# Opening projection weights loaded, split and partly multiplied inside the head of a hybrid block, with the head's small loads issued by ScalarE

## The chip, the cores and the metric

The kernel runs on one core of one Trainium2 chip. The core has five engines that run their own instruction streams: TensorE (PE, with its weight loads shown as PEld), VectorE (DVE), ScalarE (ACT), GpSimd (POOL) and SyncE (SP, which here only issues transfers). The metric is the device time of one execution in microseconds (us); lower is better. Three executions of the kernel before took 2016.12 to 2018.7 us, with a median of 2018.15.

## The reference

One layer of a streaming encoder over 512 tokens of width 1024. What matters here is its beginning. A conditioning vector gives six vectors of shifts, scales and gates; the input is normalised and modulated; and one wide projection follows.

```python
ada = (jax.nn.silu(c) @ w_ada[l] + b_ada[l])[:, None, :]
shift1, scale1, gate1, shift2, scale2, gate2 = jnp.split(ada, ADA_PARTS, axis=-1)
h = rms_norm(x, g_pre_mix[l]) * (1.0 + scale1) + shift1
proj = h @ w_in          # the first 2048 columns (m_qk) come first in the kernel
m_qk = jax.nn.silu(causal_depthwise_conv(m_qk, conv_w, conv_b))
```

Behind it come an mLSTM branch, a differential attention branch, their merge, and a sub-layer that retrieves experts (some 1170 of the 2011 us).

## The kernel before

All matrix products are made from split operands: an f32 value is the sum of a rounded part (`hi`, type fp32r) and a residue (`lo`), and a product is the three matmuls hi·hi, hi·lo and lo·hi. The names of the split weights are `whi` and `wlo`; those of the split, modulated input, transposed to 8 channel blocks of 128 by 512 tokens, are `h_hi` and `h_lo` (`hi` and `lo` inside the head).

The program is a row of blocks. Each block has one stream for each engine, and all engines meet at a barrier between two blocks, so nothing of a block is issued before the last instruction of the one ahead of it has ended.

**The head** (`head_block`) loads small rows (biases, gains, `c`, the convolution's weights, the lambda vectors), the input `x`, eight groups of `w_ada` (256 columns each, 1 MB) and, last, the first two groups of `w_in` into `con_raw`, all from SP. It then works in four pairs of groups, `(0,4) (1,5) (2,6) (3,7)`, called pair 0 to pair 3. Of each pair PE multiplies the first group (`dot_columns`, 8 matmuls that show as 16 records) and DVE the second (`ada_columns`, 8 instructions); PE transposes two channel blocks of x (`turn`) and turns the sums into columns (`turn_columns`); DVE makes shift and scale (`con_ada`, `con_scale_a`); ACT modulates the two channel blocks from PSUM into `head_h` and `con_h_hi`; and DVE subtracts (`low`) to get `con_h_lo`, one pair later. ACT also takes an exponential for lambda behind pair 2 (L320), which needs its function table loaded.

**The first projection** (`project_block`, tag `proj_m`) goes through groups of 256 columns of `w_in`. A group of the first section (kind "T", 8 groups) is two units of 128 columns; a unit is 8 channel blocks times 3 matmuls, 24 in all, into one of four PSUM banks. For each unit DVE computes the causal convolution straight from the bank (L686 once, L691 three times) and frees it; ACT applies silu. The weights of a group n are split ahead: DVE rounds (`whi`, L561), POOL subtracts (`wlo`, L488), PE waits for `wlo`. The rounding of group n+1 stands in DVE's stream ahead of the convolutions of group n:

```python
o = 1 - s
eng.wait_ge(landed[o], base + 16 * (gb // 2 + it + s + 1))
wait(eng, units, first)
...
op = eng.tensor_copy(whi[o][:], raw[o][:])
```

The first group is split in the projection block itself, in four parts of two channel blocks, rounding and residue both by DVE (L579, L581), and its unit 0 is multiplied part by part. The second group, and every later one, goes the ordinary way. I number the groups of the projection 0, 1, 2, ... and its units 0, 1, 2, ...; group 2 begins with unit 4.

Of the kernel before, what the change touches and what calls it, by code (L numbers as in the profile page):

```python
# [19 lines left out]
ALU = mybir.AluOpType  # L20
# [59 lines left out]
HBUF = 4  # L80

# [61 lines left out]
def head_block(nc, con, slots, A, x_src, hi, lo):  # L143
# [6 lines left out]
    with Alloc(nc, "head") as al:  # L150
# [12 lines left out]
        ps_t = al.ps("ps_t", [P, 512])  # L163
        ps_row = [al.ps(f"ps_row{i}", [P, 512]) for i in range(2)]
        ps_u = ps_l = ps_t
        ps_ada = al.ps("ps_ada", [P, 512])
        ps = [al.ps(f"ps{i}", [P, T]) for i in range(4)]
# [11 lines left out]
                     "row_kept"))  # L179
        in_turn = [g for g in order if g in by_pe]  # L180
        row_turned = [order.index(g) + 1 for g in in_turn]
        block = al.block()

        @block.sync
        def _(sp):
            def rows(dst, r, src, n, sem):
                sp.dma_start(dst[r:r + n, :], src.rearrange("(r p) -> r p", p=P)).then_inc(sem, 16)

            rows(rows_a, R_BADA, A["b_ada"][0], 48, rows_in)
            rows(rows_a, R_GPREMIX, A["g_pre_mix"][0], 8, rows_in)  # L190
            rows(rows_a, R_GPOSTMIX, A["g_post_mix"][0], 8, rows_in)
            rows(rows_a, R_GPREFFN, A["g_pre_ffn"][0], 8, rows_in)
            rows(rows_a, R_GPOSTFFN, A["g_post_ffn"][0], 8, rows_in)
            rows(rows_a, R_CONVB, A["conv_b"][0], 16, rows_in)
            rows(rows_a, R_C, A["c"][0], 8, rows_in)
            for t in range(NT):
                sp.dma_start(x[:, t], x_src[t * P:(t + 1) * P, :]).then_inc(x_in[t // 2], 16)
            rows(rows_b, R_CONVW, A["conv_w"][0].rearrange("w c -> (w c)"), 64, rows_b_in)
            rows(rows_b, R_MGAIN, A["m_head_gain"][0], 8, rows_b_in)
            rows(rows_b, R_DGAIN, A["d_head_gain"][0], 8, rows_b_in)  # L200
            for n, name in enumerate(("lam_q1", "lam_q2", "lam_k1", "lam_k2")):
                sp.dma_start(con.lam_cols[:, n:n + 1], A[name].rearrange("a p -> p a")).then_inc(lam_in, 16)

            for n in range(2):
                sp.dma_start(con.gate_bias[:, n:n + 1],
                             A["b_if"][:, n * HEADS:(n + 1) * HEADS].rearrange("a h -> h a")).then_inc(lam_in, 16)
            for g in order[:-2]:
                sp.dma_start(raw[:, g], A["w_ada"][g].rearrange("p (k n) -> p k n", k=KD)).then_inc(landed[g], 16)
# [24 lines left out]
        def _(pe):  # L233
# [40 lines left out]
            for p, pair in enumerate(pairs_of):  # L274
# [14 lines left out]
                for g in pair:  # L289
                    turn_columns(g)  # L290
# [2156 lines left out]
```

## Time and profile before

| | |
|---|---|
| three executions | 2016.12, 2018.15, 2018.7 us |
| span of the profiled execution, first to last instruction | 2011.3 us |
| PE busy | 1937.0 us, 96% |
| DVE busy | 1489.4 us, 74% |
| ACT, POOL busy | 719.0 and 481.5 us |
| head, up to DVE's last subtraction | 0 to 45.56 us |
| PE's first projection product | 47.10 us |

The span is the time between the first and the last instruction of one profiled execution; the device time of an execution also holds what lies around it. The profile gives no separate device time for the profiled execution, so the span is set against the median of the three: 2018.15 − 2011.3 = 6.85 us lie outside the span.

### The profile page before, as it was taken

The page shows a single profiled execution, that of the slowest core. Times are in us where ns is not written, and L with a number is a line of the kernel's source. Part 1 is how long each engine was busy: PE and PEld are TensorE (multiplying, and loading weights), DVE is VectorE, ACT ScalarE, POOL GpSimd, SP SyncE. Part 2 cuts the span into 40 slices and gives each one's busy share as a digit, 9 for nine tenths or more (in the row PEclk, how much of TensorE's full clock was granted, in tenths as well). Part 3 has the DMA queues.
Part 4 walks back from the last instruction along what each step waited for, and adds up shares of the span by engine and source line. Part 5 has one row for each costly group of instructions (what it writes and reads, how often), then busy time and mean ns, then how long its engine had stood idle before and what let it go on. Part 6 is the DMA issues. An engine that isn't in the chain of part 4 may idle for free.

```text
span 2011.3 us, 27895 instructions
## 1 busy us (share of the span) xinstructions
PE 1937.0 (96%) x10341; PEld 1714.5 (85%) x10341; DVE 1489.4 (74%) x2727; ACT 719.0 (36%) x1324; POOL 481.5 (24%) x240
## 2 busy tenths in 40 slices
PE   5999998999999989999999999999999999999998
PEld 3889776889877888899999999999988888888886
DVE  5677445364475545787889999997689889899895
ACT  4110234010252243344443444444444444444443
POOL 0443202343213113100111521111222323332221
PEclk9999999999999999999999999999999999999999
DMA  6335511354212422257767688888999999999993
GB/s 253 105 106 182 172 54 48 106 191 147 63 43 73 158 80 88 72 173 255 234 225 241 231 318 297 299 296 300 412 395 401 401 400 398 400 398 401 400 375 115
DMA packets 212642, 467.99 MB, mean 233 GB/s; under 512 B 13576, under 2 KB 157120, under 8 KB 193344
## 3 DMA queue, kind: packets, MB, share of 16 engines
q1 hardware_dynamic: 194112, 332.54, 47.6%
q0 software_dynamic: 18432, 134.23, 16.9%
q8 instruction: 51, 0.84, 0.2%
q14 instruction: 47, 0.39, 0.1%
HBM read 412.19 MB, written 54.53 MB: 232 GB/s over the span
## 4 chain that ended last, share of the span: by engine, by line
PE 52%; DVE 2%; DMA 2%; ACT 1%; issue 0%; POOLq 0%; POOL 0%; SPq 0%; ACTq 0%; DVEq 0%
PE xin_out L2038 26%; PE xin_ps_u L1994 22%; PE xin_out L2016 4%; DMA con_raw<-in_expert_u 2%; DVE in_ulo L2156 1%; ACT in_uhi L2067 0%; DVE experts_rows L1787 0%; DVE experts_acc L1806 0%; DVE over_s_stage L2170 0%; ACT L2109 0%; ACT over_v_vhi L2074 0%; DVE over_v_vlo L2305 0%; POOLq L95 0%; POOL xin_x L2147 0%; DVE over_s_stage L2253 0%
## 5 line engine op out<-in xcount | busy, mean ns | idle before, releaser
L1780 POOL DMA_INDIRECT experts_rows<-in_expert_rows,experts_idx x128 | 247.3, 1932 | 873.2 <-DVE experts_acc L1806 738.4
L1994 PE MATMUL xin_ps_u<-con_h_hi,in_uhi 128*128 128x384 f32 x1024 | 349.0, 341 | 9.4 <-DVE in_ulo L2156 7.2
L1994 PE MATMUL xin_ps_u<-con_h_hi,in_ulo 128*128 128x384 f32 x1024 | 343.3, 335 | 0.0
L1994 PE MATMUL xin_ps_u<-con_h_lo,in_uhi 128*128 128x384 f32 x1024 | 343.3, 335 | 0.0
L2038 PE MATMUL xin_out<-over_v_vhi,xin_whi 128*128 128x512 f32 x768 | 239.1, 390 | 2.1 <-DVE xin_wlo L2307 2.0
L2038 PE MATMUL xin_out<-over_v_vhi,xin_wlo 128*128 128x512 f32 x768 | 238.8, 390 | 0.0
L2038 PE MATMUL xin_out<-over_v_vlo,xin_whi 128*128 128x512 f32 x768 | 238.5, 390 | 0.0
L2156 DVE TENSOR_TENSOR in_ulo<-con_raw,in_uhi 128x1024 fp32r<-128x1024 f32 x127 | 155.5, 1224 | 78.3 <-ACT in_uhi L2067 75.9
L488 POOL TENSOR_TENSOR weights_wlo<-con_raw,weights_whi 128x2048 fp32r<-128x2048 f32 x32 | 147.5, 4609 | 251.9 <-DVE weights_whi L561 251.9
L1994 PEld LDWEIGHTS xin_ps_u<-con_h_hi,in_uhi 128*128 128x128 f32 x1024 | 193.1, 189 | 13.7 <-DVE in_ulo L2156 11.1
L1994 PEld LDWEIGHTS xin_ps_u<-con_h_lo,in_uhi 128*128 128x128 f32 x1024 | 193.2, 189 | 0.0
L1994 PEld LDWEIGHTS xin_ps_u<-con_h_hi,in_ulo 128*128 128x128 f32 x1024 | 192.7, 188 | 0.0
L2038 PEld LDWEIGHTS xin_out<-over_v_vhi,xin_whi 128*128 128x128 f32 x768 | 144.0, 188 | 33.4 <-DVE over_v_vlo L2305 2.7
L2074 ACT ACTIVATE over_v_vhi<-con_raw 128x1024 fp32r<-128x1024 f32 x128 | 135.0, 1055 | 103.8 <-DMA con_raw<-in_expert_v 88.6
L2092 ACT ACTIVATE in_act<-xin_ps_u 128x384 f32<-128x384 f32 x128 | 62.9, 491 | 300.2 <-PE xin_ps_u L1994 300.2
L2038 PEld LDWEIGHTS xin_out<-over_v_vhi,xin_wlo 128*128 128x128 f32 x768 | 144.3, 188 | 29.9
L2038 PEld LDWEIGHTS xin_out<-over_v_vlo,xin_whi 128*128 128x128 f32 x768 | 144.3, 188 | 29.7
L2305 DVE TENSOR_TENSOR over_v_vlo<-con_raw,over_v_vhi 128x1024 fp32r<-128x1024 f32 x128 | 156.4, 1222 | 9.1 <-ACT over_v_vhi L2074 8.8
L1806 DVE SCALAR_TENSOR_TENSOR experts_acc<-experts_rows,experts_coef,experts_acc 128x1024 f32<-128x1024 f32 x127 | 162.8, 1282 | 0.1
L1787 DVE SCALAR_TENSOR_TENSOR experts_rows<-experts_rows,con_h 128x1024 f32<-128x1024 f32 x128 | 156.3, 1221 | 0.1
L2067 ACT ACTIVATE in_uhi<-con_raw 128x1024 fp32r<-128x1024 f32 x127 | 133.9, 1054 | 9.3 <-DMA con_raw<-in_expert_u 9.0
L2076 ACT ACTIVATE xin_whi<-xin_wt 128x384 fp32r<-128x384 f32 x128 | 67.2, 525 | 177.7 <-DVE xin_wt L2302 177.2
(344 smaller groups left out, 3742.4 us busy)
## 6 DMA issues: line engine op xcount, KB each, us to landing
con_raw<-in_expert_u SPq DMA_DIRECT2D x128, 512.0 KB, 4.7
con_raw<-in_expert_v SPq DMA_DIRECT2D x128, 512.0 KB, 12.0
con_raw<-in_w_in SPq DMA_DIRECT2D x38, 1024.0 KB, 6.0
act_scratch<-in_act SPq DMA_DIRECT2D x128, 192.0 KB, 2.4
experts_hot<-act_scratch SPq DMA_DIRECT2D x128, 192.0 KB, 11.8
gate_scratch<-in_stage SPq DMA_DIRECT2D x12, 1024.0 KB, 7.1
gate_scratch<-over_s_stage SPq DMA_DIRECT2D x12, 1024.0 KB, 7.7
experts_hot<-gate_scratch SPq DMA_DIRECT2D x16, 768.0 KB, 14.1
```

The source lines that it names most:

```text
L488: pool.tensor_tensor(wlo[s][:], raw[s][:], as_f32(whi[s][:]), ALU.subtract).then_inc(w_lo, 1)
L1780: pool.indirect_dma_start(out=self.rows[:, r % ROWS, :], out_offset=None, in_=table, in_offset=at).then_inc(self.row_in[r % ROWS], 16)
L1787: dve.scalar_tensor_tensor(out=u, in0=u, scalar=1.0, in1=h0, op0=ALU.mult, op1=ALU.mult, accum_out=self.dots[:, r:r + 1]).then_inc(self.do ...
L1806: dve.scalar_tensor_tensor(out=self.acc[:], in0=v, scalar=self.coef[:, r:r + 1], in1=self.acc[:], op0=ALU.mult, op1=ALU.add).then_inc(self ...
L1994: mm = pe.matmul(ps_u[s % 2][:, 0:TD], a[s % 2][:, k, :], m[:, k, P:T], start=(i == 0), stop=(i == 3 * KD - 1))
L2016: mm = pe.matmul(ps_g[b][:, k, :], hot_j[q % 2][:, 4 * b + k, :], hot_i[q % 2][:, 4 * b + k, :], start=True, stop=True)
L2038: product = lambda s, t, h, w, m, **flags: pe.matmul(out[t][h][:], w[s][:, t * P:(t + 1) * P], m[s][:, h * 512:(h + 1) * 512], **flags)
L2067: act.activation(uhi[n % 2][:], cut_of[n % U_RING], ACT.Copy).then_inc(hi_done, 1)
L2074: act.activation(vhi[s][:], v[s], ACT.Copy).then_inc(vhi_done, 1)
L2076: act.activation(whi[s][:], wt[n % 2][:], ACT.Copy).then_inc(whi_done, 1)
L2156: dve.tensor_tensor(ulo[n % 2][:], cut_of[n % U_RING], as_f32(uhi[n % 2][:]), ALU.subtract).then_inc(lo_done, 1)
L2305: dve.tensor_tensor(vlo[s][:], v[s], as_f32(vhi[s][:]), ALU.subtract).then_inc(vlo_done, 1)
```

## The change

Five things are changed together.

1. The 16 small loads go from SP's stream to the top of ACT's stream, ahead of ACT's first activation. SP begins with `x`.
2. SP issues the two `w_in` groups ahead of the last pair's `w_ada` halves, not behind them.
3. The head splits both `w_in` groups whole: ACT rounds (`split_hi`, group 0 in pair 2, group 1 behind lambda's exponential) and DVE subtracts (`split_lo`, group 0 in pair 2 with the `low` of blocks 4 and 5 behind it, group 1 in pair 3 behind the scale). The split in four parts is gone from the projection block.
4. The head multiplies channel blocks 0 to 5 (of 8) of units 0 to 3: unit 0 ahead of pair 3's `dot_columns`, units 1 to 3 at the end of PE's stream. The four banks are handed on to the projection block, whose units 0 to 3 then multiply only channel blocks 6 and 7.
5. PSUM is laid out anew to have room for these banks: one `ps_row` in place of two, and some of the transposes in the banks.

```diff
+BEGUN, BEGUN_K = 4, 6
...
         @block.sync
         def _(sp):
-            def rows(dst, r, src, n, sem):
...
             for g in order[:-2]:
                 sp.dma_start(raw[:, g], A["w_ada"][g].rearrange("p (k n) -> p k n", k=KD)).then_inc(landed[g], 16)
+            slots.load_ahead(sp, w_group(A["w_in"][0], C_QK))
             for half, sems in enumerate(([landed[g] for g in order[-2:]], late)):
...
-            slots.load_ahead(sp, w_group(A["w_in"][0], C_QK))
...
+            def begin_unit(u):
+
+                s, c = divmod(u, 2)
+                if c == 0:
+                    pe.wait_ge(w_lo, s + 1)
+                if u == 0:
+                    pe.wait_ge(lam_exp, 1)
+                    pe.wait_ge(hi_done, 4)
+                for k in range(BEGUN_K):
+                    if u == 0 and k % 2 == 0:
+                        pe.wait_ge(lo_done, k + 2)
+                    cs = slice(c * P, (c + 1) * P)
+                    ops = ((slots.whi, hi), (slots.whi, lo), (slots.wlo, hi))
+                    for n, (a, m) in enumerate(ops):
+                        pe.matmul(bank[u][:], a[s][:, k, cs], m[:, k, :], start=(k == 0 and n == 0), stop=False)
...
+                if p == 3:
+                    begin_unit(0)
                 for g in pair:
                     if g in by_pe:
                         dot_columns(g)
...
+            for u in range(1, BEGUN):
+                begin_unit(u)
+
         @block.scalar
         def _(act):
+            rows(act, rows_a, R_C, A["c"][0], 8, rows_in)
+            rows(act, rows_a, R_BADA, A["b_ada"][0], 48, rows_in)
...
             act.wait_ge(cols_ready, 1)
...
+            def split_hi(s):
+                act.wait_ge(slots.landed[s], 16)
+                act.activation(slots.whi[s][:], slots.raw[s][:], ACT.Copy).then_inc(w_hi, 1)
...
+                if p == 2:
+                    split_hi(0)
                 act.wait_ge(scale_done, p + 1)
...
                     act.activation(esum[:], ps_l[:, 0:2], ACT.Exp).then_inc(lam_exp, 1)
+                    split_hi(1)
...
+            def split_lo(s):
+                dve.wait_ge(w_hi, s + 1)
+                dve.tensor_tensor(slots.wlo[s][:], slots.raw[s][:], as_f32(slots.whi[s][:]),
+                                  ALU.subtract).then_inc(w_lo, 1)
...
-                if p > 0:
+                if p in (1, 2):
                     for k in (2 * p - 2, 2 * p - 1):
                         low(k)
+                if p == 2:
+                    split_lo(0)
+                    for k in (4, 5):
+                        low(k)
+            split_lo(1)
...
-        before = 0 if split_first else 1
-        bank = [al.ps(f"bank{i}", [P, 512]) for i in range(4)]
-        part_hi, part_lo = al.sem("part_hi"), al.sem("part_lo")
+        before = 2 if begun else 1
+        home = [al.ps(f"bank{i}", [P, 512]) for i in range(4)]
+        bank = begun or home
...
+                            if begun and opening:
+
+                                ks = range(BEGUN_K, KD)
...
-                        if eng is nc.vector and (following or not last_group):
+                        ready = isinstance(it, int) and gb + 2 * it + s + 1 < before
+                        if eng is nc.vector and not ready and (following or not last_group):
```

**Order on DVE at the start of the projection block.** Before, from the block's branch on: four parts of group 0's split, then the rounding of group 1 (L561), then units 0 and 1's convolutions.

```order
L573 UNCONDITIONAL_BRANCH [waits barrier_Pool_Activation_PE_DVE_SP_release]
L579 CAST weights_whi<-con_raw 128x512 [waits con_landed0]
L581 TENSOR_TENSOR weights_wlo<-con_raw,weights_whi 128x512 [waits proj_m_part_hi]
...
L581 TENSOR_TENSOR weights_wlo<-con_raw,weights_whi 128x512 [waits proj_m_w_hi]
L561 CAST weights_whi<-con_raw 128x2048 [waits con_landed1]
L686 TENSOR_SCALAR proj_m_acc<-proj_m_bank,con_cols_b,con_cols_a 128x512 [waits proj_m_units]
```

Now the same place; the first rounding in the block is that of group 2, behind the convolutions of units 0 and 1.

```order
L612 UNCONDITIONAL_BRANCH [waits barrier_Pool_Activation_PE_DVE_SP_release]
L717 TENSOR_SCALAR proj_m_acc<-head_bank,con_cols_b,con_cols_a 128x512 [waits proj_m_units]
L722 SCALAR_TENSOR_TENSOR proj_m_acc<-head_bank,con_cols_b,proj_m_acc 128x511 [waits proj_m_conv]
L722 SCALAR_TENSOR_TENSOR proj_m_acc<-head_bank,con_cols_b,proj_m_acc 128x510 [waits proj_m_conv]
L722 SCALAR_TENSOR_TENSOR proj_m_acc<-head_bank,con_cols_b,proj_m_acc 128x509 [waits proj_m_conv]
L717 TENSOR_SCALAR proj_m_acc<-head_bank,con_cols_b,con_cols_a 128x512 [waits proj_m_units]
...
L600 CAST weights_whi<-con_raw 128x2048 [waits proj_m_units,con_landed0]
L717 TENSOR_SCALAR proj_m_acc<-head_bank,con_cols_b,con_cols_a 128x512 [waits proj_m_silu_done,proj_m_units]
```

Group 2's rounding stood there before as well, behind those convolutions; what moved is the work of PE that lay beside them, 36 of the 48 matmuls of units 0 and 1, and as many of units 2 and 3, which now stand in the head.

**Order on PE around pair 3.** Unit 0's 18 matmuls now stand between pair 2's `turn_columns` (L251) and pair 3's `dot_columns` (L235):

```order
L251 MATMUL head_ps_ada<-con_ones,head_acc 128x1
L274 MATMUL head_bank<-con_h_hi,weights_whi 128x512 [waits head_hi_done,head_lo_done,head_lam_exp,head_w_lo]
L274 MATMUL head_bank<-con_h_lo,weights_whi 128x512
L274 MATMUL head_bank<-con_h_hi,weights_wlo 128x512
...
L274 MATMUL head_bank<-con_h_hi,weights_wlo 128x512
L235 MATMUL head_ps_row<-head_raw,con_silu_c 1x256 [waits head_row_kept,head_landed3]
L235 MATMUL head_ps_row<-head_raw,con_silu_c 1x256 x3
L235 MATMUL head_ps_row<-head_raw,con_silu_c 1x256 [waits head_late0]
L235 MATMUL head_ps_row<-head_raw,con_silu_c 1x256 x3
```

Before, L248 (the same `dot_columns`) followed there at once, with a wait for `head_row_kept` and `head_landed3` alone.

**Order on ACT at the start.** The table load that stood first (before its wait for `cols_ready`) now stands behind the 16 issues:

```order
L315 DMA con_gate_bias<-in_b_if 4x1 x2
L318 ACT_TABLE_LOAD
L318 ACTIVATE con_silu_c<-con_cols_a 128x8 [waits head_cols_ready]
L324 ACTIVATE head_junk,head_ss<-head_x 128x1024 [waits head_x_in0]
L324 ACTIVATE head_junk,head_ss<-head_x 128x1024 [waits head_summed,head_x_in0]
```

What moved are the 16 issues, from SP to the place ahead of the first of these rows.

## Rows read from the trace of the kernel before

**Rows 1.** The page: span, and busy time of each engine.

```profile
span 2011.3 us, 27895 instructions
PE 1937.0 (96%) x10341; PEld 1714.5 (85%) x10341; DVE 1489.4 (74%) x2727; ACT 719.0 (36%) x1324; POOL 481.5 (24%) x240
```

**Rows 2.** Busy time by stretch, with the granted clock (PEclk).

```profile
core 0: us, PE busy (x) PEld busy (x) DVE busy (x) ACT busy (x) POOL busy (x), PEclk, DMA share, GB/s
...
19.60:35.20 15.60, 14.03 (x85) 8.64 (x85) 11.74 (x32) 6.68 (x11) 0.00 (x0) 1.00 1.01 382
...
41.70:47.09 5.39, 0.00 (x0) 0.00 (x0) 4.05 (x10) 4.03 (x5) 0.00 (x0) 0.51 0.00 0
47.09:51.95 4.86, 4.85 (x11) 3.80 (x12) 4.17 (x7) 0.04 (x1) 0.50 (x1) 0.50 0.13 15
51.95:71.50 19.55, 19.55 (x87) 16.18 (x86) 10.32 (x14) 1.90 (x3) 8.74 (x2) 1.00 0.36 109
```

**Rows 3.** Timeline of the start: start us, duration us, engine, line, operation.

```profile
0.79 1.28 ACT L294 ACT_TABLE_LOAD   x1 [0.79 <-PEq L2428]
0.79 0.39 SPq L187 DMA_DIRECT2D head_rows_a<-in_b_ada  x1
3.35 1.78 SPq L197 DMA_DIRECT2D head_x<-in_x  x4
5.18 0.56 SPq L187 DMA_DIRECT2D head_rows_b<-in_conv_w  x1
5.40 0.21 ACT L294 ACTIVATE con_silu_c<-con_cols_a 128x8 f32<-128x8 f32 x1 [3.33 <-DVE con_cols_a L325]
8.13 1.06 ACT L300 ACTIVATE head_junk<-head_x 128x1024 f32<-128x1024 f32 x1 [2.52 <-DMA head_x<-in_x]
9.16 3.04 SPq L208 DMA_DIRECT2D head_raw<-in_w_ada  x6
11.34 1.06 ACT L300 ACTIVATE head_junk<-head_x 128x1024 f32<-128x1024 f32 x1 [0.82 <-DMA head_x<-in_x]
13.55 0.19 ACT L300 ACTIVATION_READ_ACCUMULATOR head_junk<-head_x 128x1 f32 x1
```

**Rows 4.** Timeline of pairs 2 and 3.

```profile
29.48 3.61 PE L248 MATMUL head_ps_row<-head_raw,con_silu_c 128*1 128x256 f32 x16
33.13 0.37 ACT L308 ACTIVATE head_row<-head_ps_row 1x256 f32<-1x256 f32 x1 [1.62 <-PE head_ps_row L248]
35.11 3.61 PE L248 MATMUL head_ps_row<-head_raw,con_silu_c 128*1 128x256 f32 x16
35.22 0.23 DVE L352 TENSOR_TENSOR con_ada<-head_ps_ada,con_cols_a 128x2 f32<-128x2 f32 x2 [1.00 <-PE head_ps_ada L264]
35.56 1.29 DVE L336 TENSOR_TENSOR con_h_lo<-head_h,con_h_hi 128x512 fp32r<-128x512 f32 x2
35.68 0.78 ACT L314 ACTIVATE head_h<-head_ps,con_ada,con_scale_a 128x512 f32<-128x512 f32 x1 [2.18 <-DVE con_scale_a L356]
39.78 0.17 ACT L320 ACTIVATE head_esum<-head_ps_t 128x2 f32<-128x2 f32 x1
44.87 0.69 DVE L336 TENSOR_TENSOR con_h_lo<-head_h,con_h_hi 128x512 fp32r<-128x512 f32 x1 [0.64 <-ACT con_h_hi L316]
```

**Rows 5.** Timeline of the projection's start, units 0 to 3.

```profile
45.89 0.43 DVE L579 CAST weights_whi<-con_raw 128x512 fp32r<-128x512 f32 x1 [0.33 <-PEq L95]
60.61 0.81 DVE L686 TENSOR_SCALAR proj_m_acc<-proj_m_bank,con_cols_b,con_cols_a 128x512 f32<-128x512 f32 x1 [2.27 <-PE proj_m_bank L534]
63.70 1.22 DVE L561 CAST weights_whi<-con_raw 128x2048 fp32r<-128x2048 f32 x1
65.00 4.62 POOL L488 TENSOR_TENSOR weights_wlo<-con_raw,weights_whi 128x2048 fp32r<-128x2048 f32 x1 [8.93 <-DVE weights_whi L561]
66.05 0.81 DVE L686 TENSOR_SCALAR proj_m_acc<-proj_m_bank,con_cols_b,con_cols_a 128x512 f32<-128x512 f32 x1 [1.14 <-PE proj_m_bank L534]
71.49 0.81 DVE L686 TENSOR_SCALAR proj_m_acc<-proj_m_bank,con_cols_b,con_cols_a 128x512 f32<-128x512 f32 x1 [2.27 <-PE proj_m_bank L534]
```

**Rows 6.** Groups by line, all of the span: count, busy us, mean ns.

```profile
L1738 ACT ACTIVATE weights_whi<-con_raw 128x2048 fp32r<-128x2048 f32 x7 | 13.4, 1913 | 2.8 <-PEq L95 1.5 <-DMA con_raw<-in_w_query 1.3
L1433 DVE TENSOR_TENSOR weights_wlo<-con_raw,weights_whi 128x2048 fp32r<-128x2048 f32 x2 | 4.6, 2286 | 1.0 <-ACT weights_whi L1364 1.0
```

**Rows 7.** `con_raw`: landing times of the two issued at 14.2 and 14.7.

```profile
L395 SPq DMA_DIRECT2D con_raw<-in_w_in x2: 455/7071/13687, 14.2 to 14.7; - x2
DMA to landing us min/median/max: 22.9/24.1/25.2
```

**Rows 8.** `con_raw`, the one issued at 50.26 in the projection block.

```profile
DMA to landing us min/median/max: 5.2/5.2/5.2
```

More of the change, by code:

```diff
@@ L162, in head_block @@
         h = al.sb("h", [P, HBUF, T])
[L163 to L167, printed above, removed]
+        bank = [al.ps(f"bank{i}", [P, T]) for i in range(BEGUN)]
+        ps_t = ps_u = ps_l = bank[0]
+        ps_row, ps_ada = al.ps("ps_row", [P, 512]), al.ps("ps_ada", [P, 512])
+        turned_to = [al.ps(f"ps{i}", [P, T]) for i in range(2)]
+        ps = [turned_to[0], turned_to[1], bank[2], bank[3]] + 2 * turned_to
+        begun_of = {2: 0, 3: 0, 4: 1, 5: 2, 6: 5, 7: 6}
         rows_in, rows_b_in, consts, cols_ready, silu_ready = map(
@@ L179, in head_block @@
                      "row_kept"))
+        w_hi, w_lo = al.sem("w_hi"), al.sem("w_lo")
         in_turn = [g for g in order if g in by_pe]
@@ L243, in dot_columns @@
                 pe.wait_ge(landed[g], 16)
-                wait(pe, row_kept, i - 1)
+                wait(pe, row_kept, i)
                 for k in range(KD):
@@ L247, in dot_columns @@
                         pe.wait_ge(late[order[-2:].index(g)], 16)
-                    mm = pe.matmul(ps_row[i % 2][0:1, 0:GC], con.silu_c[:, k:k + 1], raw[:, g, k, :], start=(k == 0),
+                    mm = pe.matmul(ps_row[0:1, 0:GC], con.silu_c[:, k:k + 1], raw[:, g, k, :], start=(k == 0),
                                    stop=(k == KD - 1))
@@ L307, in _ @@
                             act.wait_ge(summed_up, row_turned[n_pe - 2])
-                        act.activation(row[n_pe % 2][:], ps_row[n_pe % 2][0:1, 0:GC], ACT.Copy).then_inc(row_kept, 1)
+                        act.activation(row[n_pe % 2][:], ps_row[0:1, 0:GC], ACT.Copy).then_inc(row_kept, 1)
                         n_pe += 1
+                if p == 2:
+                    split_hi(0)
                 act.wait_ge(scale_done, p + 1)
@@ L374, in _ @@
                 low(k)
+    return bank
 class Slots:
@@ L430, in project_block @@
         slots.loads += g0 // 2
-        parts = [slice(k, k + 2) for k in range(0, KD, 2)]
         is_gates = lambda n: plan[-1][0] == "T1" and isinstance(n, int) and g0 - 2 <= n < g0
@@ L475, in _ @@
                     for s in range(2):
-                        if isinstance(it, int) and gb + 2 * it + s == 0:
+                        if isinstance(it, int) and gb + 2 * it + s < before:
                             continue
@@ L497, in _ @@
                     for s in range(2):
-                        very_first = isinstance(it, int) and gb + 2 * it + s == 0
-                        if not very_first:
+                        opening = isinstance(it, int) and gb + 2 * it + s < before
+                        if not opening:
                             pe.wait_ge(w_lo, gb + 2 * it + s + 1 - before)
@@ L574, in _ @@
         def _(dve):
-            if split_first:
-                dve.wait_ge(landed[0], base + 16)
-            for n, part in enumerate(parts if split_first else ()):
-                hi_sem, lo_sem = (part_hi, part_lo) if n < len(parts) - 1 else (w_hi, w_lo)
-                dve.tensor_copy(whi[0][:, part], raw[0][:, part]).then_inc(hi_sem, 1)
-                dve.wait_ge(hi_sem, n + 1 if hi_sem is part_hi else 1)
-                dve.tensor_tensor(wlo[0][:, part], raw[0][:, part], as_f32(whi[0][:, part]),
-                                  ALU.subtract).then_inc(lo_sem, 1)
             empty_vector(dve, view(dve), units)
```

58 lines of the change are left out of this document (26 added, 32 removed).

## The prediction

> **What bounds the kernel now.** I read the page first: PE is busy for 96% of the span, the next engine for 74% [rows 1]. Blocks follow each other over a barrier, so what the head or the start of the projection gains or loses is carried to the end one for one; nothing later works against an absolute time. I therefore read only the first 80 us closely: busy time by stretch, then the timeline of the start, of pairs 2 and 3, and of the first units. PE has one long gap left there: it does nothing from 41.70 to 47.09, while ACT and DVE finish pair 3 and DVE splits the first part of group 0 [rows 2]. Behind this gap the granted clock is 0.50 for 4.86 us, then 1.00 [rows 2]. The change is about these two losses: 5.4 us of gap and the slow start behind it.
>
> **The yardstick.** Whatever the head does, the test is when unit 4, the first unit of group 2, can begin. DVE reads unit 0 to 3's banks 5.44 us apart (60.61, 66.05, 71.49) [rows 5], which is 24 matmuls at 0.227 us each. Unit 3 is read at 71.49; its last matmul drains about 0.15 us before that reaches DVE, so unit 4 begins at about 71.3 now, with no gap and at clock 1.00. It has no gap since group 2's rounding starts at 63.70 and POOL's residue runs from 65.00 for 4.62 us, to 69.6 [rows 5]: 1.7 us in hand.
>
> **Step 1, the start: +0.1 us.** SP takes 2.56 us to issue the seven small loads ahead of x (0.79 to 3.35) and 3.98 us for the nine behind (5.18 to 9.16) [rows 3], 6.54 us together. Those leave SP, so x is issued at 0.79 and lands 2.56 us earlier. But they now stand ahead of ACT's own work, and so does its table load. At SP's prices ACT is through its issues at 0.79 + 6.54 = 7.33, has its table at 8.61 (1.28 us) and silu at 8.85. Its four squares then start at 8.85, where they start at 8.13 now; now they lose 0.82 us between the second and the third to x's second half [rows 3], which then is there. They end 4.97 us on, at 13.8, where the last read ends at 13.74 [rows 3]. Everything of pairs 0 to 2 follows from the squares over DVE and PE, so it moves by +0.1 us. ACT has no issue in this trace; the bounds are −1.2 (the table load is not in the way) and +1.4 (each issue a fifth dearer than on SP), and I take SP's price as it is the same kind of instruction.
>
> **Step 2, the w_in groups before the last pair: 0.** Both lie beside other work. They land at 37.1 and 39.9 now [rows 7], behind all else. In their new place 2.1 MB of `w_ada` that lay ahead of them come behind, which at the 382 GB/s of the head's middle [rows 2] is 5.5 us, and everything starts 2.56 us earlier: group 0 lands near 29.0 and group 1 near 31.8. ACT asks for group 0 at 33.5 and for group 1 at 40. The last pair's halves are then last, by 37.3; DVE asks for them at 40.5 and PE at 46.5. The cover is 3 us or more each; were it gone, ACT would hold back pair 2's modulation by what is missing.
>
> **Step 3, splitting in pair 2.** ACT copies the third row from 33.13 to 33.50 [rows 4], then rounds group 0 for 1.91 us (the row of 2048 elements [rows 6]), to 35.4. It waits for the scale until 35.68 anyway [rows 4], so this is hidden by 0.3 us. DVE subtracts blocks 2 and 3 to 36.85, then group 0's residue for 2.29 us [rows 6] to 39.1, then blocks 4 and 5 to 40.5, and only then multiplies pair 3's second group, to 44.5 (3.6 us later than now). ACT's exponential ends at 39.95 [rows 4]; bank 0 holds its input, so unit 0 waits for it. With the +0.1, **unit 0 starts at 40.1**.
>
> **Step 4, unit 0 ahead of pair 3.** This is the step that costs in the head. PE is idle from 35.1 to 40.1, where it now runs pair 3's `dot_columns` [rows 4]. The nearest row for 5.0 us of idleness is the gap of 5.4 us behind which the clock is 0.50: 11 matmuls take 4.86 us there, not 2.5 [rows 2], a price of 2.4 us. I take it whole; below it stands 0. The Trainium skill (TensorE: Matmul & The Clock Gate, Part 1) has the rule that a long enough idle stretch of PE brings the clock to half rate until it has been busy again. By that rule this gap pays the 2.4 us; without it the sum below would be 7.4 and not 9.8. Unit 0's 18 matmuls take 4.86 + 7 × 0.227 = 6.4 us, to 46.5. Then `dot_columns`, turns and columns: in pair 2 these keep PE from 29.48 to 35.11, 5.63 us [rows 4], so to 52.2. ACT's and DVE's rest of pair 3 follows from there (con_ada 5.74 us after the start of the dot product in pair 2, and 9.6 us with modulation and last subtraction, plus 2.3 for group 1's residue) and ends near 57, beside units 1 to 3: 54 × 0.227 = 12.25 us, to 64.4. **The head now ends with PE, at 64.5**, where it ends with DVE's subtraction at 45.56 (44.87 + 0.69 [rows 4]).
>
> **Step 5, the barrier and the four short units.** DVE's first instruction comes 0.33 us behind the barrier [rows 5]; I take 64.9 for PE. Four units of 6 matmuls are 1.36 us each: unit 3 is through at 70.3, where now it is at 71.3. So far the change has gained 1.0 us: the gap of 5.4 and the slow start are gone, but nearly as much gap and slow start stand ahead of unit 0.
>
> **Step 6, the wait for group 2.** DVE can't keep this pace. Unit 0 is complete at 64.9 + 1.36 + 0.15 = 66.4. A unit's convolution takes 3.09 to 3.17 us (60.61 to 63.70 [rows 5]), two of them 6.3 us, and group 2's rounding stands behind both: 72.7. SP issues its load at 64.9, behind the barrier, and it lands 5.2 us later [rows 8], at 70.1, so the load is not the last. POOL begins 1.30 us after the rounding does and takes 4.62 + 0.1 [rows 5]: 72.7 + 1.3 + 4.7 = **78.7**. Before, 48 matmuls of units 0 and 1 and as many of 2 and 3 lay beside this chain; now 24 short ones do. PE waits from 70.3 to 78.7, 8.4 us; behind it are queued all of PE's units, and so everything. Unit 4 starts 78.7 − 71.3 = 7.4 us later than now, and after a gap longer than the 5.4 us one it starts at clock 0.50: 2.4 us more. What is late next is group 3: DVE's convolutions of units 2 and 3 and its rounding end at 81.5, POOL at 86.2; units 4 and 5 keep PE till 92, so no further wait, and from there the rhythm is that of before.
>
> **Sum:** +7.4 + 2.4 = **+9.8 us**, and the profiled span would be 2011.3 + 9.8 = 2021.1. Set on the median of the three executions: 2018.15 + 9.8 = **2028.0 us**, 0.49% slower. About 0.2% (4 us) is what a measurement of this kernel can tell from no change.
>
> **The rivals.**
> - *The clock stays up ahead of unit 0* (the gap of 5.0 us is shorter than the one seen, and both are only some 10% apart, which speaks against it): −2.4 us, so +7.4, 2025.6. Chance 0.13.
> - *ACT's issues are dear or land late*, since ACT must finish all 16 before silu and squares: +1 to +3 us on top, 2029 to 2031. SP's own 0.39 and 0.56 us for the first and the eighth [rows 3] speak against it. Chance 0.09.
> - *Moving the w_in loads doesn't bring them early enough.* If group 0 still landed only 2.6 us sooner than now, at 34.5, ACT's rounding would end at 36.4 and hold pair 2's modulation, the exponential and unit 0 for 0.8 us: 2028.8. Chance 0.04.
> - *Not slower: the wait for group 2 is covered.* If group 2's residue were there by 70.3, only the 1.0 us gain of step 5 would be left, 2017.1 (2014.7 if the clock also stayed up ahead of unit 0). It decides from the point where the chain of load, rounding and residue takes 5.4 us from the barrier on, in place of 13.8. The load alone takes 5.2, and rounding and residue 6.0 more, even with no convolution ahead. Chance 0.06, for an error of mine in DVE's order or a hidden start of the load.
> - The forecast itself: 0.68.
>
> **How the numbers follow.** The predicted time is the forecast's, 2028.0. Its own range, with ±1 for the start and the drain times and ±1 for the median of a few executions, is 2026 to 2030. The range of 8 in 10 takes in the clock rival (2025.6 less 1.5) and most of the dear issues: 2024.0 to 2031.0. Slower by over 0.2% are the forecast and the first three rivals, less a little for a sum of small gains: 0.93. Within 0.2%: 0.05, most of the covered wait. Faster by over 0.2%: 0.02.
>
> **What would show it.** In the profile of the changed kernel: the squares start near 8.9 and end near 13.8 (step 1); `landed` waits of ACT ahead of the rounding are absent (step 2); ACT's rounding fits between row copy and modulation (step 3); PE idle from 35 to 40, granted clock 0.5 behind it, `dot_columns` of pair 3 near 46.5 (step 4); the projection's first product near 64.9 and a last DVE instruction of the head some 7 us earlier (steps 4 and 5); two convolutions ahead of the rounding of group 2 near 72.7, PE's wait on `weights_wlo` of 8 to 9 us, and clock 0.5 behind it (step 6). The prediction is wrong if this wait is under 4 us, or if the head's PE stream ends before 60.

## The result

| | before | now |
|---|---|---|
| median | 2017.13 us of 4 executions (2013.64 to 2018.7) | 2026.75 us of 4 (2024.53 to 2027.69) |
| ratio of now to before as recorded, with its 95% interval | | 1.0059 [1.0046, 1.0071] |
| profiled execution: span | 2011.3 us | 2025.9 us |

The change makes the kernel slower. The recorded ratio, 0.59%, is 2017.13 × 0.0059 = 11.9 us, with an interval of 9.3 to 14.3 us. It is not the quotient of the two medians: these differ by 9.6 us, which lies inside the same interval. Run again beside 23 executions of before, the kernel gave 1.0063 [1.0047, 1.0078], 12.7 us (9.5 to 15.7). The forecast was +9.8 us. So the times alone cannot tell 9.8 us from 12; what was missed shows in the traces.

The page of the changed kernel, its span and busy times. They answer to [rows 1]:

```profile
span 2025.9 us, 27886 instructions
PE 1944.3 (96%) x10341; PEld 1716.6 (85%) x10341; DVE 1488.7 (73%) x2720; ACT 722.9 (36%) x1326; POOL 448.2 (22%) x239
```

PE runs as many matmuls as before and is busy for 7.3 us more: they run slower in places. The other part of the loss is idle time.

The loss sits at the beginning. DVE's first instruction on the projection's `w_ada`, the same one in both kernels, first before and then now:

```profile
141.46 0.35 DVE L135 TENSOR_SCALAR proj_m_ada_acc<-proj_m_ada_w,con_silu_c 128x256 f32<-128x256 f32 x1
155.55 0.35 DVE L136 TENSOR_SCALAR proj_m_ada_acc<-proj_m_ada_w,con_silu_c 128x256 f32<-128x256 f32 x1
```

It comes 14.1 us later, and the two spans differ by 14.6 us. I call it the landmark below.

**Where it is lost.** What PE waits for in the first 100 us of the changed kernel (us in all, times, longest):

```profile
PE head_bank L572 <- POOL weights_wlo L529: 7.9, 1, 7.9
PE head_bank L274 <- DVE weights_wlo L371: 4.9, 1, 4.9
PE head_ps_ada L251 <- DVE head_acc L139: 2.3, 1, 2.3
PE head_ps_row L235 <- DMA head_raw<-in_w_ada: 1.9, 1, 1.9
PE head_ps L257 <- DVE head_x L362: 1.9, 1, 1.9
```

The first is the wait for group 2, the second the gap ahead of unit 0. Unit 0 waits for several things at once, and the view names one of them, group 0's residue, which DVE had ready at 43.28. The last was ACT's exponential, whose input lies in bank 0:

```profile
44.01 0.17 ACT L350 ACTIVATE head_esum<-head_bank 128x2 f32<-128x2 f32 x1
```

It ends at 44.18, and unit 0 starts at 44.28. Busy time by stretch of the same kernel: gap ahead of unit 0, unit 0, units 1 to 3, projection until the wait, the wait, unit 4 with the first matmuls of unit 5. It answers to [rows 2]:

```profile
40.00:44.28 4.28, 0.00 (x1) 0.03 (x1) 4.28 (x5) 4.25 (x7) 0.00 (x0) 0.86 0.01 2
44.28:51.21 6.93, 6.93 (x19) 5.19 (x19) 3.87 (x9) 1.70 (x1) 0.00 (x0) 0.59 0.00 0
56.80:69.10 12.30, 12.30 (x56) 10.01 (x55) 3.95 (x7) 2.79 (x4) 0.00 (x0) 1.00 0.00 1
69.50:75.10 5.60, 5.53 (x24) 4.43 (x24) 3.77 (x5) 1.92 (x2) 0.00 (x0) 1.00 0.82 257
75.10:83.23 8.13, 0.19 (x1) 0.00 (x0) 7.85 (x12) 1.26 (x2) 4.51 (x1) 0.63 0.26 83
83.23:91.30 8.07, 8.07 (x27) 6.52 (x28) 2.61 (x4) 0.63 (x1) 4.59 (x1) 0.74 0.42 130
```

The column before the last two is the granted clock. After each long gap it is down: 0.59 over unit 0, 0.74 over 83 to 91. The timeline around the projection's start, to be read against [rows 5]:

```profile
69.57 0.47 PE L572 MATMUL head_bank<-con_h_hi,weights_whi 128*128 128x512 f32 x1 [0.30 <-PEq L96]
71.23 0.81 DVE L717 TENSOR_SCALAR proj_m_acc<-head_bank,con_cols_b,con_cols_a 128x512 f32<-128x512 f32 x1 [10.24 <-PE head_bank L572]
77.37 1.22 DVE L600 CAST weights_whi<-con_raw 128x2048 fp32r<-128x2048 f32 x1
78.67 4.51 POOL L529 TENSOR_TENSOR weights_wlo<-con_raw,weights_whi 128x2048 fp32r<-128x2048 f32 x1 [62.44 <-DVE weights_whi L600]
83.23 0.80 PE L572 MATMUL head_bank<-con_h_hi,weights_whi 128*128 128x512 f32 x1 [7.95 <-POOL weights_wlo L529]
91.30 0.81 DVE L717 TENSOR_SCALAR proj_m_acc<-head_bank,con_cols_b,con_cols_a 128x512 f32<-128x512 f32 x1 [5.42 <-PE head_bank L572]
```

DVE had been idle for 10.24 us when unit 0 came. Then two convolutions, the rounding and POOL's 4.51 us had to pass before PE could go on, which is the chain of step 6. The load is not the last link: issued at 69.52 and landing 5.2 us later, it is there some 2.6 us ahead of the rounding. Unit 4's bank is read at 91.30.

**The start.** ACT, then PE, in the first 37 us of the changed kernel; to be read against [rows 3, 4]:

```profile
7.23 0.78 ACTq L315 DMA_DIRECT2D con_gate_bias<-in_b_if  x2
8.04 1.28 ACT L318 ACT_TABLE_LOAD   x1 [8.04 <-issue]
9.87 0.21 ACT L318 ACTIVATE con_silu_c<-con_cols_a 128x8 f32<-128x8 f32 x1 [0.55 <-DVE con_cols_a L356]
14.65 0.19 ACT L324 ACTIVATION_READ_ACCUMULATOR head_junk<-head_x 128x1 f32 x1
```

```profile
9.12 0.41 PE L223 MATMUL head_bank<-con_ident,head_rows_a 104*128 104x104 f32 x1 [9.12 <-DMA head_rows_a<-in_conv_b]
11.43 5.76 PE L235 MATMUL head_ps_row<-head_raw,con_silu_c 128*1 128x256 f32 x16 [1.90 <-DMA head_raw<-in_w_ada]
19.07 1.09 PE L257 MATMUL head_ps<-con_ident,head_x 128*128 128x128 f32 x8 [1.88 <-DVE head_x L362]
22.98 1.01 PE L251 MATMUL head_ps_ada<-con_ones,head_acc 128*128 128x1 f32 x4 [2.28 <-DVE head_acc L139]
24.16 6.22 PE L235 MATMUL head_ps_row<-head_raw,con_silu_c 128*1 128x256 f32 x16
33.71 3.61 PE L235 MATMUL head_ps_row<-head_raw,con_silu_c 128*1 128x256 f32 x16
```

ACT has its table by 9.32, but silu comes at 9.87, because the rows land only at 9.12. Pair 1's product takes 6.22 us, where at full clock it takes 3.61. The granted clock over it was 0.57, and before it was 1.00 over the same product (the windows answer to [rows 2], now first):

```profile
24.16:30.38 6.22, 6.22 (x18) 1.84 (x18) 3.91 (x11) 2.78 (x4) 0.00 (x0) 0.57 1.10 354
22.53:26.14 3.61, 3.61 (x18) 1.32 (x18) 3.36 (x10) 2.78 (x4) 0.00 (x0) 1.00 0.99 416
```

Pair 2's product begins at 33.71; before it was 29.48 [rows 4]. The prediction had 0.1 us of these 4.2.

### The profile page after: what moved, and what is told of

Same layout as the page of the kernel before. It is cut to its first block, busy times and chain, and to the rows that moved or that the text cites. A ratio compares the mean times of both kernels' runs of the same rounds, so it can differ in the third digit from the quotient of the medians.

```text
span 2025.9 us, 27886 instructions
## 1 busy us (share of the span) xinstructions
PE 1944.3 (96%) x10341; PEld 1716.6 (85%) x10341; DVE 1488.7 (73%) x2720; ACT 722.9 (36%) x1326; POOL 448.2 (22%) x239
## 4 chain that ended last, share of the span: by engine, by line
PE 52%; DVE 2%; DMA 2%; ACT 1%; issue 1%; SPq 0%; POOLq 0%; POOL 0%; ACTq 0%; DVEq 0%
PE xin_out L2069 26%; PE xin_ps_u L2025 22%; PE xin_out L2047 4%; DMA con_raw<-in_expert_u 2%; DVE in_ulo L2187 1%; ACT in_uhi L2098 0%; DVE experts_rows L1818 0%; DVE experts_acc L1837 0%; DVE over_s_stage L2201 0%; ACT L2140 0%; ACT over_v_vhi L2105 0%; POOLq L96 0%; DVE over_v_vlo L2336 0%; POOL xin_x L2178 0%; DVE over_s_stage L2284 0%
## 5 line engine op out<-in xcount | busy, mean ns | idle before, releaser
L1811 POOL DMA_INDIRECT experts_rows<-in_expert_rows,experts_idx x128 | 218.7, 1709 | 901.9 <-DVE experts_acc L1837 765.7
L529 POOL TENSOR_TENSOR weights_wlo<-con_raw,weights_whi 128x2048 fp32r<-128x2048 f32 x31 | 142.8, 4606 | 267.5 <-DVE weights_whi L600 267.5
```

What stands on the lines that cost most here:

```text
L529: pool.tensor_tensor(wlo[s][:], raw[s][:], as_f32(whi[s][:]), ALU.subtract).then_inc(w_lo, 1)
L1811: pool.indirect_dma_start(out=self.rows[:, r % ROWS, :], out_offset=None, in_=table, in_offset=at).then_inc(self.row_in[r % ROWS], 16)
```

## The experiments

All ratios are the recorded ones, to the kernel before, run beside it on the same chip. I turn a ratio into microseconds at 2015 us, the median of before in these runs (2014.2 to 2015.2). The intervals reach some 2.5 us to either side, so a difference of less than about 3.5 us between two versions of the changed kernel is not clear of noise, and the profile has to show it.

**1. The change again.** No edit; it is the base for experiments 6, 7 and 8.

> The changed kernel once more, beside its own repairs on one chip: ratio to before 1.0055 to 1.0062; PE's wait on weights_wlo for group 2 again 7.9 to 8.0 us. Both theories expect the same; it is the base for the three others.

Measured: 2028.28 us against 2015.15, ratio 1.0063 [1.0047, 1.0078]. The wait for group 2 is 8.0 us again. In this profile pair 1's product takes 5.30 us, and pair 2's begins at 32.22: the start has cost 2.7 us here, not 4.2.

**2. The small loads alone.** The kernel before with the 16 loads on ACT, nothing else changed.

```diff
-            rows(rows_a, R_BADA, A["b_ada"][0], 48, rows_in)
...
         def _(act):
+            rows(act, rows_a, R_C, A["c"][0], 8, rows_in)
...
```

> The kernel before with only the 16 small loads moved to the top of ACT's stream. Theory A: 1 to 4 us slower than before (1.1 us for the late squares, 2.6 us more when the clock falls over pair 1's product); in the profile silu near 9.9, pair 1's product 5 to 6 us. Theory B: within 0.3 us of before (ratio 1.000).

Measured: 2017.85 us, ratio 1.0014 [1.0006, 1.0023], or +2.8 us (1.2 to 4.6). So this part costs, and the +0.1 of step 1 is outside its interval. The profile shows how (its execution, at 2023.5 us, was the longest of 11, so it shows the mechanism and not its usual size):

```profile
9.18 0.41 PE L220 MATMUL head_ps_t<-con_ident,head_rows_a 104*128 104x104 f32 x1 [9.18 <-DMA head_rows_a<-in_conv_b]
24.10 6.52 PE L232 MATMUL head_ps_row<-head_raw,con_silu_c 128*1 128x256 f32 x16
```

The rows land at 9.18, and pair 1's product is slow, as in the changed kernel. The edit does two things at once, though: silu comes later, and SP's issues come earlier (`w_ada` at 2.72, where it was at 9.16).

**3. The small loads back on SP, all else as changed.** Run twice, on two chips.

```diff
-            rows(act, rows_a, R_C, A["c"][0], 8, rows_in)
+            rows(sp, rows_a, R_C, A["c"][0], 8, rows_in)
...
```

> The changed kernel with the 16 small loads back at the top of SP's stream, where they stood before; all else as changed. Theory A (the head's start is a step of its own: late rows, then a gap of PE that brings the clock to 0.5 over pair 1's product): silu near 5.4 us in place of 9.87, the squares end near 13.7 in place of 14.84, pair 1's 16 records take 3.6 us in place of 6.2, unit 0 starts near 40.2 in place of 44.28; span 3.5 to 4.2 us shorter than the changed kernel's, ratio to before about 1.0040. Theory B (the start is worth only its 0.1 us and the slow pair 1 is chance of an execution): span within 1.5 us of the changed kernel's, ratio near 1.0055.

> The run with all small loads on SP once more, since its ratio to before (1.0058) and its span (2.9 us shorter than the changed kernel's) disagreed. If the loads cost 2.8 us in this kernel as they do alone: about 1.0047. If the clock takes the gain back in pair 2: about 1.0058 again, with one product of pairs 0 to 2 beyond the first at half clock in the profile.

Measured: 1.0058 [1.0045, 1.0071] and 1.0047 [1.0034, 1.006]. The changed kernel had 1.0059 and 1.0063, so this gives back 0.2 us by one pair of runs and 3.2 by the other. Neither is clear of noise. In the profiles unit 0 starts at 41.84 and 42.01, where it started at 44.28 and, in experiment 1, at 42.78. The profile of the second run:

```profile
5.39 0.21 ACT L318 ACTIVATE con_silu_c<-con_cols_a 128x8 f32<-128x8 f32 x1 [3.31 <-DVE con_cols_a L356]
22.80 3.62 PE L251 MATMUL head_ps_row<-head_raw,con_silu_c 128*1 128x256 f32 x16
29.75 5.30 PE L251 MATMUL head_ps_row<-head_raw,con_silu_c 128*1 128x256 f32 x16
```

Silu is where it was in before, 5.40 [rows 3], and pair 1's product is quick. But now pair 2's takes 5.30 us, at a granted clock of 0.68, so 1.7 us are lost again. In both profiles of this kernel it does. It need not: experiments 9 and 10 below have the same instructions on PE up to this point, and there it takes 5.30 us in one and 3.62 in the other. The same kernel differs too: pair 1's product took 6.22 us in one profile of the changed kernel and 5.30 in the other. So how far the clock falls in the head differs between executions, and a profile shows one draw of it.

**4. Half of them back.** The 7 `rows_a` loads on SP ahead of x, the other 9 on ACT.

```diff
-            rows(act, rows_a, R_C, A["c"][0], 8, rows_in)
...
+            rows(sp, rows_a, R_C, A["c"][0], 8, rows_in)
```

> The changed kernel with only the seven loads of rows_a back at the top of SP's stream; the other nine stay on ACT. If the late landing of rows_a behind x is what makes silu late: silu is ready by 8 us (ACT still has nine issues and the table load ahead), squares end near 13.7, pair 1 at clock 1.00 or not by chance; 1 to 3 us less than the changed kernel. If instead ACT's issues set it: silu as late as in the changed kernel, no gain.

Measured: ratio 1.0054 [1.0039, 1.0068]; within the interval of the changed kernel, so as a gain it is inconclusive. As an observation it is not:

```profile
6.31 0.21 ACT L318 ACTIVATE con_silu_c<-con_cols_a 128x8 f32<-128x8 f32 x1
10.11 1.06 ACT L324 ACTIVATE head_junk<-head_x 128x1024 f32<-128x1024 f32 x1 [3.59 <-DMA head_x<-in_x]
```

Silu is done at 6.5, and the first square waits until 10.11 for x. Before, x was there at 8.13 [rows 3], behind the same seven loads on SP and issued at the same time (3.39 against 3.35). So the rows' lateness is mended, and the squares are still late: they end at 15.1, not near 13.7 as expected. x lands 2.0 us later, and two things can be the cause, which this run does not separate. The nine other loads run on ACT's queue beside x, and SP, rid of them, issues `w_ada` right behind x, at 5.28 in place of 9.16:

```profile
5.28 3.47 SPq L202 DMA_DIRECT2D head_raw<-in_w_ada  x6
```

From 4 to 6 us, when `w_ada` had hardly been issued, the DMA engines moved 81 GB/s, where they moved 236 before; so at least part of the delay is there ahead of `w_ada`. The Trainium skill (DMA: Bandwidth & Descriptors, "Issuing engines are not separate DMA queues") says that transfers started by ScalarE and SyncE run on the same 16 DMA engines and interleave, so that a second issuing engine saves only issue time. This run agrees: 3.9 us of issuing are gone from SP, and x, which shares the 16 engines with whatever else is under way, lands later.

**5. Fewer blocks multiplied in the head.** Four, then two of the eight.

```diff
-BEGUN, BEGUN_K = 4, 6
+BEGUN, BEGUN_K = 4, 4      # experiment 5a
+BEGUN, BEGUN_K = 4, 2      # experiment 5b
```

> The changed kernel with four channel blocks of units 0 to 3 multiplied in the head in place of six, so that 12 matmuls of each unit, not 6, lie beside the split of group 2. The wait theory: PE's wait on weights_wlo for group 2 falls from 7.95 us to about 4.3 (chain of 15.2 us from the projection's first product, cover of 10.9), span about 3.9 us shorter than the changed kernel's. The rival (the loss sits in the head, in unit 0 and the longer stream of PE): the span stays, since PE has the same number of matmuls in all.

> As the run with four channel blocks, with two: 18 matmuls of each unit beside the split of group 2. The wait theory: chain of 17.4 us against a cover of 16.3, a wait of about 1.1 us, which is too short for the clock to fall, so the 2.4 us of half clock behind it go too: span 9 to 10 us shorter than the changed kernel's, ratio to before 0.999 to 1.001. The rival: the span stays within 2 us of the changed kernel's.

Measured: 1.0048 [1.0036, 1.006] with four and 1.0033 [1.0021, 1.0045] with two, that is 2.2 to 3.0 and 5.2 to 6.0 us under the changed kernel. The first is not clear of noise by itself, the second is. PE's waits, four blocks first:

```profile
PE head_bank L274 <- DVE weights_wlo L371: 4.9, 1, 4.9
PE head_bank L572 <- POOL weights_wlo L529: 3.9, 1, 3.9
```

```profile
PE head_bank L274 <- DVE weights_wlo L371: 6.1, 2, 4.9
...
PE head_bank L572 <- POOL weights_wlo L529: 0.9, 1, 0.9
```

The wait for group 2 goes 7.9, 3.9, 0.9 as work comes back beside DVE's chain, which is the mechanism of step 6. The time follows it less than the expectation for two blocks had it (9.7 us). One reason stands in the last fence: with 6 matmuls for each unit, PE gets to unit 2 before DVE has group 1's residue, and waits 1.2 us there (6.1 in two waits, of which 4.9 is the old one). The other 3 us or so are not explained, and lie within the noise. In the four-block profile the wait of 3.9 us had a price in clock as well; the window behind it:

```profile
78.39:84.00 5.61, 5.61 (x18) 4.43 (x19) 2.58 (x3) 0.64 (x1) 2.92 (x1) 0.70 0.60 187
```

**6. Group 2's rounding earlier.** SP loads groups 2 and 3 at the end of the head, each as soon as its buffer is free (`w_lo`), and DVE rounds group 2 between the convolutions of units 0 and 1.

```diff
+            for n in range(2):
+                src = w_group(A["w_in"][0], C_QK)(sp, 1, n)
+                sp.wait_ge(w_lo, n + 1)
+                sp.dma_start(slots.raw[n][:], src).then_inc(slots.landed[n], 16)
...
+                            if begun and eng is nc.vector and isinstance(it, int) and (gb, it, s, c) == (0, 0, 0, 0):
+                                eng.wait_ge(landed[0], base + 32)
+                                eng.wait_ge(units, 2)
+                                eng.tensor_copy(whi[0][:], raw[0][:]).then_inc(w_hi, 1)
```

> The changed kernel with groups 2 and 3 loaded at the end of the head (behind the two residues) and group 2's rounding moved one place up in DVE's stream, between the convolutions of units 0 and 1; POOL still subtracts. The wait theory: one convolution less in the chain, 10.6 us from the projection's first product to unit 4 in place of 13.66, wait 4.9 in place of 7.95, span 3 us shorter than the changed kernel's, ratio about 0.0015 lower. The rival, that the wait is set by the landing of the load or by POOL and not by DVE's order: wait as before, no gain.

Measured: 1.0043 [1.0028, 1.0057], 4.0 us less than the change beside it, which is at the edge of the noise. The profile's longest wait of PE behind the head:

```profile
PE head_bank L576 <- POOL weights_wlo L533: 4.9, 1, 4.9
```

One convolution (3.1 us) is out of the chain, and the wait is 3.0 us shorter than 7.9.

**7. Its residue too.** As experiment 6, but DVE itself subtracts group 2 right behind the rounding, and rounds group 3 behind unit 1's convolution.

```diff
+                                eng.wait_ge(w_hi, 1)
+                                eng.tensor_tensor(wlo[0][:], raw[0][:], as_f32(whi[0][:]), ALU.subtract).then_inc(w_lo, 1)
...
```

> As the run with the rounding one place up, and DVE also subtracts group 2 there (2.29 us in place of POOL's 4.6), with group 3's rounding right behind the convolution of unit 1. The wait theory: unit 4 starts 8.2 to 8.4 us after the projection's first product, PE waits 2.7 us, the clock stays at 1.00 behind it, so 5.3 us of wait and 2.0 of half clock are gone: 7 us shorter than the changed kernel, ratio to before 1.0020 to 1.0028. The rival (the wait only moves on to group 3, since DVE carries more): unit 6 waits instead and under 3 us are gained.

Measured: 1.0034 [1.0022, 1.0046], 5.8 us less than the change beside it. The timeline's row for unit 4, a window from inside the gap to 1.5 us behind it, and the window after that:

```profile
76.89 0.50 PE L584 MATMUL head_bank<-con_h_hi,weights_whi 128*128 128x512 f32 x1 [2.64 <-DVE weights_wlo L628]
```

```profile
75.80:78.40 2.60, 1.51 (x7) 1.26 (x8) 2.53 (x4) 0.00 (x0) 0.00 (x0) 1.00 0.15 26
78.40:90.00 11.60, 11.60 (x53) 9.60 (x52) 11.25 (x15) 1.90 (x3) 4.62 (x1) 1.00 0.53 174
```

PE's gap is 2.64 us, and the clock stays at 1.00, where behind the gap of 7.95 it was down. The rival, that the wait moves on to group 3, is out: PE waits 0.3 us there.

**8. Unit 0 later.** The head's unit 0 goes behind pair 3's `dot_columns` and transposes; all else as changed.

```diff
-                if p == 3:
-                    begin_unit(0)
                 for g in pair:
                     if g in by_pe:
                         dot_columns(g)
...
                     turn(k)
+                if p == 3:
+                    begin_unit(0)
```

> The changed kernel with unit 0's 18 matmuls moved behind pair 3's dot product and transposes, ahead of its turned columns. The head theory (unit 0 ahead of pair 3 leaves PE idle for 5 us and holds pair 3 back): pair 3's product runs at 39.3 in the gap, unit 0 still starts near 44.3 but at clock 1.00 or close to it, and nothing of pair 3 but the columns stands behind it, so PE ends the head 4.5 to 7 us earlier, and the span is that much shorter; the wait for group 2 stays at 7.9. The rival (PE's stream has the same work in either order, and DVE's residues are what is waited for): less than 1.5 us.

Measured: 1.0035 [1.0023, 1.0047], 5.6 us less than the change beside it. PE's timeline:

```profile
38.97 3.61 PE L235 MATMUL head_ps_row<-head_raw,con_silu_c 128*1 128x256 f32 x16
43.90 0.47 PE L274 MATMUL head_bank<-con_h_hi,weights_whi 128*128 128x512 f32 x1 [0.29 <-issue]
49.15 0.48 PE L274 MATMUL head_bank<-con_h_hi,weights_whi 128*128 128x512 f32 x1
```

Pair 3's product now fills the gap, unit 0 starts at about the time it did (43.90 against 44.28) with its matmuls at full clock (1.00 granted from 43.90 to 49.00), and units 1 to 3 follow at 49.15. Unit 0 still starts right behind the exponential, which now ends at 43.80; what changed is that PE works until then. The old place in the order cost the gap of some 5 us and the half clock behind it. The wait for group 2 is still 8.0 us.

**9. and 10. All remedies together.** Loads on SP (3), groups 2 and 3 early and split by DVE (6, 7), unit 0 later (8); with six blocks, and with four.

```diff
-BEGUN, BEGUN_K = 4, 6
+BEGUN, BEGUN_K = 4, 4      # experiment 10; 9 keeps six
```

> The changed kernel with three repairs together: small loads back on SP, unit 0 behind pair 3's product and transposes, group 2 split early by DVE (groups 2 and 3 loaded in the head). If the three losses are separate and add up (5.7 us for the place of unit 0, 5.8 for the split, 1 to 3 for the loads), it comes to 0.9985 to 1.0000 of before. The rival, that they overlap (one gap mended opens the next, as DVE carries more): 1.0010 to 1.0030.

> The same with four channel blocks in the head in place of six. Units 0 to 3 then give 10.9 us of cover to a chain of 9.6 us, so the last 2.6 us of wait for group 2 go: 0.9970 to 0.9990 of before, faster than the kernel before. The rival (DVE sets the pace of units 0 to 5 now): no better than with six blocks.

Measured: 2010.9 us, 0.9985 [0.9974, 0.9995], with six, and **2008.82 us, 0.9974 [0.9963, 0.9984]**, with four. Both beat the kernel before, by 3.0 and 5.2 us; the first interval only just excludes no change. The page's span of the second, and the stretch from pair 3 to behind unit 4:

```profile
span 2004.3 us, 27840 instructions
```

```profile
40.00:85.00 45.00, 44.70 (x203) 36.47 (x202) 34.30 (x48) 10.28 (x14) 8.81 (x2) 1.00 0.29 93
```

PE is idle for 0.3 us in 45, and the clock is 1.00 throughout. The six-block version has the wait of 2.6 us left. Against the changed kernel, taken midway between its two ratios, the six-block one gains 1.0061 − 0.9985 = 0.0076, 15.3 us; its parts alone gave 5.8, 5.6 and 0.2 to 3.2, together 11.6 to 14.6. So the losses add up within the noise. That four blocks beat six by 2.2 us is not clear of it.

The landmark shows the same inside single executions. It stood at 155.55 and 153.72 in the two profiles of the changed kernel, at 150.32 with four blocks and 147.89 with two, at 152.30, 147.81 and 147.93 in experiments 6, 7 and 8, and at 139.48 and 134.60 in the last two; before, it was 141.46. Behind it the profiles drift apart by some microseconds more (experiment 8 is 6.5 us behind before at the landmark and 10.4 at the end), which is part of the noise in the times.

## Why the prediction was right, and where it missed

The forecast was slower, 2028.0 us, range 2024 to 2031. Measured were 2026.75 and 2028.28, and the cause named, DVE's chain to group 2, is the largest wait. Steps 2 to 6 held in their mechanism; step 1 did not. That the absolute time came so close is in part luck: the forecast was set on 2018.15, and in the later runs before had medians of 2014.2 to 2015.2. Set on 2015.15 it would have been 2025.0, against 2028.28 measured beside it, and the missing part is about the start.

- **Step 1, the start, failed.** It said +0.1 us. The profile has the squares' end at 14.84, 1.1 us later than before, where 13.8 was forecast. That is inside the step's own bounds. The premise that failed is the next one, that everything of pairs 0 to 2 moves by as much as the squares: pair 1's product took 2.6 us longer at the lower clock, and PE's small matmuls right ahead of it 0.5 us longer (1.18 where it was 0.67), so pair 2 began 4.2 us late (2.7 in experiment 1's profile). Over several executions the moved loads alone cost 2.8 us (1.2 to 4.6). Of the 1.0 us by which silu is late, 0.7 is ACT's issues (they end at 8.01, against 7.33, so the table is there at 9.32 and not 8.61), and the rest the rows, which landed only at 9.12 and came to silu over PE and DVE at 9.87; I had let them land by their issue times. What was missed behind that is what PE does: gaps of 1.90, 1.88 and 2.28 us around pair 0, and a product at 0.58 of its speed behind them (3.61 of 6.22). The bound of +1.4 came from issue prices alone and did not hold the step. The rival *ACT's issues are dear or land late*, with a chance of 0.09 and a price of +1 to +3 us, is what happened in size, though its reason, ACT's issues, explains only the first 0.7 us.
- **Step 2, w_in.** The two loads land at 5.8 + 22.2 = 28.0 and 6.3 + 24.6 = 30.9 us (forecast 29.0 and 31.8), 9.6 us ahead of ACT's first rounding at 37.64, so the rival of late loads is out. The changed kernel's group of these two issues (count, ns min/median/max, first and last start), answering to [rows 7]:

```profile
L437 SPq DMA_DIRECT2D con_raw<-in_w_in x2: 468/7678/14889, 5.8 to 6.3; - x2
...
DMA to landing us min/median/max: 22.2/23.4/24.6
```

- **Step 3.** ACT's rounding and DVE's subtraction lie in pair 2; unit 0 starts at 44.28 behind the exponential, which is 40.1 and the 4.2 us of step 1. Right.
- **Step 4.** Unit 0 was to take 6.4 us, and takes 6.93 at a clock of 0.59, behind a wait of 4.86: a price of 0.41 × 6.93 = 2.8 us where 2.4 was taken. So the rival in which the clock stays up is out. Experiment 8 shows the price of the gap and the clock together: 5.6 us. PE ends the head, as forecast.
- **Step 5.** First product at 69.57; 64.9 and the excess of the head is 69.6 (4.2 from step 1, 0.5 from unit 0). Right.
- **Step 6.** Forecast: rounding at 72.7, a wait of 8.4 us, unit 4 at 78.7, slow start behind. Measured: rounding at 77.37 and unit 4 at 83.23, 4.7 and 4.5 later for the reason above; a wait of 7.95; and a clock of 0.74 over the next 8.07 us, a price of 0.26 × 8.07 = 2.1 us where 2.4 was taken. Experiment 5 gives the chain more cover, 6 and 7 shorten it, and each time the wait shrinks by about as much.
- **The sum.** In the profiled pair unit 4 begins 83.23 − 71.3 = 11.9 us later, where 7.4 was forecast, and with the 2.1 us of slow clock behind it this is 14.0, against 14.1 at the landmark. For the medians the best size of step 1 is experiment 2's: with 2.8 us in place of 0.1 the sum is 12.5; measured were 11.9 and 12.7. The intervals of both are too wide to confirm it.
- **The time outside the span was wrong.** I took 6.85 us to lie outside the span. Each later run gives both numbers for one execution, and they differ by 1.7 to 2.4 us. The profiled execution of before was thus one of its shorter ones, some 2013 (the fourth on record, 2013.64, fits). Since I added a difference to a median, the forecast did not depend on it. A comparison of the two profiled spans (14.6 us) would have.

What stays open: what the small loads cost inside the changed kernel (0.2 and 3.2 us by two pairs of runs); whether the loads on ACT's queue or the earlier `w_ada` delay x; and what decides in which executions the clock falls during pair 2.

## What to carry to other kernels

Moving a bound engine's work ahead of a barrier also takes away the cover it gave to the chain that prepares the next weights; before moving it, count what that chain takes from the barrier on, and move the chain too. Where an engine must stand still for a few microseconds, look for something that can run there: the order of two independent pieces on PE was worth 5.6 us here, part of it in clock. Loads moved to another engine's queue were not free here: the move alone cost 2.8 us (experiment 2).

## What the runs showed of the hardware

- 16 small loads on ACT's queue beside x on SP's: the rows landed at 8.83 to 9.58 us in eight profiles, where they landed at 4.66 before. With nine of them there and `w_ada` issued 3.9 us sooner, x landed 2.0 us later (10.11 against 8.13). ACT's queue moves next to nothing, as the page of the changed kernel has it (packets, MB, share):

```profile
q10 hardware_dynamic: 880, 0.10, 0.0%
```

- The granted clock after a gap of 2.64 us was 1.00 (experiment 7), after 3.91 us it was 0.70 over the next 5.6 us (experiment 5, four blocks), after 4.86 us 0.59 over the next 6.9 us, after 7.95 us 0.74 over the next 8.1. In all eight profiles with all 16 small loads on ACT, pair 1's product, behind three gaps of 1.2 to 2.7 us around pair 0, took 5.3 to 6.5 us; in the six with `rows_a` on SP it took 3.61 or 3.62. So several short gaps in a row went with a lower clock, where one of the same length did not. PE's work between the gaps differed as well, and which of the two counts is not shown.
- SP's issue of the second `w_in` group took 14.89 us (the 468/7678/14889 ns above), with x, six groups of `w_ada` and one of `w_in` issued ahead of it; the first `w_in` issue took 0.47 us. Before, the second of the two took 13.69 us [rows 7]. The issues behind it, the last pair's halves, came at 21.26. What it waits for is not shown.
- The same program's executions spread by several microseconds (before: 2010.9 to 2020.1 in one series of 23), with the clock of single stretches differing between them.
